# Low-rank and gate weights at full shape, and an earlier score merge, in a hybrid attention and convolution block

## The diff under test

The low-rank weights `wlr` get 128 columns and the gate weights `wg` 128 rows, the added ones zero, and `lrT` gets 128 rows; the products then have 128 x 128 weights. `wlr` is cleared by GpSimd ahead of its load, and the load now writes 32 of every 128 columns. `wlr` moves to memory that is used again after the first stage. In VectorE's part of a round, the merge of the second half of the scores comes ahead of the second pair of backward states and of the upper z gate.

```diff
-        wg = sb("wg", [32, 2, 512], BF16, side="right")
-        lrT = sb("lrT", [32, S], BF16, side="right")
-        wlr = sb("wlr", [128, KC, 32], BF16, side="right")
+        wg = sb("wg", [128, 2, 512], BF16, side="right")
+        lrT = sb("lrT", [128, S], BF16, side="right")
...
+            wlr = sb("wlr", [128, KC, 128], BF16, p1, "right")
...
-                        ins = e.matmul(ps[0:32, b, :], lhsT=wlr[:, k, :], rhs=hT[:, g, k, :], start=(k == 0), stop=(k == KC - 1))
+                        ins = e.matmul(ps[:, b, :], lhsT=wlr[:, k, :], rhs=hT[:, g, k, :], start=(k == 0), stop=(k == KC - 1))
...
-                    e.activation(out=lrT[:, g * 512:(g + 1) * 512], in_=ps[0:32, 6, :], func=AF.Copy).then_inc(free_s[6], 1)
+                    e.activation(out=lrT[:, g * 512:(g + 1) * 512], in_=ps[:, 6, :], func=AF.Copy).then_inc(free_s[6], 1)
...
                         q_decays(r)
                         k_decays(r)
+                        score_merge("A1", r - 1)
                         bwd_states("S_lo", r - 1)
                         z_gate("vz_hi", r)
-                        score_merge("A1", r - 1)
...
-                e.dma_start(out=wlr[:].rearrange("p k r -> p (k r)"), in_=w_lr_d).then_inc(s_wlr, 16)
+                e.memset(wlr[:], 0.0).then_inc(s_wlz, 1)
+                e.wait_ge(s_wlz, 1)
+                e.dma_start(out=wlr[:, :, 0:32], in_=w_lr_d.rearrange("p (k r) -> p k r", k=KC)).then_inc(s_wlr, 16)
                 e.memset(gexp[:], 1.0).then_inc(s_cst, 1)
```

More of the change, by code:

```diff
@@ L219, in build @@
         s_cst, s_ld, s_wg, s_wlr = sem("const_set"), sem("const_loaded"), sem("wg_loaded"), sem("wlr_loaded")
+        s_wlz = sem("wlr_cleared")
         s_nb, s_gexp = sem("nbias_done"), sem("gexp_done")
```

## The program it belongs to

```python
h = rmsnorm(x, norm_g)                                # (4096, 1024) per core
proj = h @ w_in                                       # 7200 columns
q, k, v, z_a, lr_f, lr_b, b_gate, c_gate, h_c, z_c = split(proj)   # lr_f, lr_b: 16 columns each
g_f = log_sigmoid(lr_f @ w_gk_f + b_gk_f) / 16.0      # gates: 16 -> 512 columns, 128 per head
g_b = log_sigmoid(lr_b @ w_gk_b + b_gk_b) / 16.0
o = gla(q, k, v, g_f, forward) + gla(q, k, v, g_b, backward, strict)   # 4 heads, dk 128, dv 256
y_a = rmsnorm(o) * gla_norm_g * silu(z_a)
y_c = b_gate * (conv3(c_gate * h_c) + conv_b) * silu(z_c)
out = rmsnorm(x + concat(y_a, y_c) @ w_out, final_g)
```

## Where the time went without the edit

| what | value |
|---|---|
| median of 3 runs | 1210.79 us (1210.4 to 1211.91) |
| the profiled execution, its own time | 1210.77 us |
| its span, slowest of 8 cores | 1208.9 us (cores 1206.6 to 1208.9) |
| granted TensorE clock of the cores | 0.995 to 0.997 |
| PE busy | 1167.5 us, 97% |
| DVE busy | 785.9 us, 65% |
| ACT busy | 694.0 us, 57% |
| POOL busy | 446.9 us, 37% |
| chain that ended last | PE 88%, DMA 3%, DVE 3%, ACT 2%, issue 2%, POOL 1% |
| low-rank products (L298), 128x32 weights | 64, 16.9 us, 411 ns each |
| gate products (L380, L382), 32x128 weights | 32 and 32, 12.3 and 11.9 us, 385 and 372 ns each |

### One profiled run, no edit

One profiled execution on the slowest core, in us unless ns is written; L12 is line 12 of the kernel. 1 busy time (PEld: TensorE's weight loads), 2 busy tenths in 40 slices (PEclk: granted clock), 3 DMA queues, 4 the chain that ended last, 5 costly groups with the idle time before them and its releaser, 6 DMA issues.

```text
span 1208.9 us, 23471 instructions; the slowest of 8 cores (1206.6 to 1208.9 us)
## 1 busy us (share of the span) xinstructions
PE 1167.5 (97%) x6384; PEld 573.6 (47%) x6384; DVE 785.9 (65%) x1313; ACT 694.0 (57%) x1549; POOL 446.9 (37%) x682
## 2 busy tenths in 40 slices
PE   4799999999999999999999999999999999999996
PEld 2344544444555444455544445545444455554442
DVE  4477767776677777567677776666776755554332
ACT  5678647774555677655557775556777634333221
POOL 3033342335555323475552235555242423220000
PEclk9999999999999999999999999999999999999998
DMA  9456314303333101082421004536263646777762
GB/s 233 119 137 149 95 26 85 70 19 67 83 88 66 49 36 53 9 123 88 81 58 49 36 36 58 108 113 175 84 131 106 163 155 212 223 231 232 231 210 87
DMA packets 64814, 132.19 MB, mean 109 GB/s; under 512 B 5776, under 2 KB 38704, under 8 KB 64432
## 3 DMA queue, kind: packets, MB, share of 16 engines
q1 hardware_dynamic: 49600, 97.04, 26.2%
q0 software_dynamic: 15088, 33.66, 15.7%
HBM read 101.41 MB, written 46.14 MB: 122 GB/s over the span
## 4 chain that ended last, share of the span: by engine, by line
PE 88%; DMA 3%; DVE 3%; ACT 2%; issue 2%; POOL 1%; SPq 0%; DVEq 0%; ACTq 0%; POOLq 0%
PE ps L286 33%; PE ps L356 18%; PE ps L409 17%; PE ps L395 4%; PE ps L389 4%; DMA wc<-w_cv 2%; PE ps L442 1%; PE ps L452 1%; PE ps L328 1%; PE ps L333 1%; PE ps L298 1%; PE ps L500 1%; PE ps L331 1%; DMA xt<-x 1%; PE ps L312 1%
## 5 line engine op out<-in xcount | busy, mean ns | idle before, releaser
L286 PE MATMUL ps<-hT,wc 128*128 128x512 bf16 x2048 | 464.3, 379 | 6.5 <-DMA wc<-w_cv 6.5
L286 PEld LDWEIGHTS ps<-hT,wc 128*128 128x128 bf16 x2048 | 198.1, 98 | 223.2 <-issue 11.7
L409 PE MATMUL ps<-whd,hT 128*128 128x512 bf16 x1024 | 231.5, 379 | 0.1
L356 PE MATMUL ps<-wo,yt 128*128 128x512 bf16 x896 | 204.3, 379 | 0.1
L1105 POOL TENSOR_SCALAR sf<-T,Dall 128x256 bf16<-128x256 f32 x124 | 114.3, 922 | 193.6 <-DVE T L885 180.1
L409 PEld LDWEIGHTS ps<-whd,hT 128*128 128x128 bf16 x1024 | 97.5, 98 | 115.9 <-issue 9.0
L1097 POOL TENSOR_SCALAR sbs<-T,Dall 128x256 bf16<-128x256 f32 x124 | 113.3, 925 | 68.3 <-DVE T L859 66.6
L356 PEld LDWEIGHTS ps<-wo,yt 128*128 128x128 bf16 x896 | 87.5, 98 | 98.4 <-issue 0.3
L1069 POOL TENSOR_TENSOR yc<-t,sgz 128x512 bf16<-128x512 f32 x64 | 84.2, 1315 | 123.6 <-DVE t L751 123.6
L735 DVE TENSOR_TENSOR sgz<-ps,sgz 128x512 f32<-128x512 f32 x64 | 44.3, 692 | 115.8 <-ACT sgz L571 115.8
L549 ACT ACTIVATE junk_o<-ps 128x256 bf16<-128x256 f32 x128 | 48.7, 380 | 116.9 <-PE ps L333 108.9
(11 more groups left out here) (105 smaller groups left out, 1839.2 us busy)
## 6 DMA issues: line engine op xcount, KB each, us to landing
xt<-x SPq DMA_DIRECT2D x32, 512.0 KB, 8.8
x<-x SPq DMA_DIRECT2D x32, 512.0 KB, 6.6
out<-r POOLq DMA_DIRECT2D x32, 512.0 KB, 5.3
t_scratch<-t2r SPq DMA_DIRECT2D x24, 512.0 KB, 2.7
t2r<-t_scratch SPq DMA_DIRECT2D x24, 512.0 KB, 4.9
wc<-w_cv POOLq DMA_DIRECT2D x32, 256.0 KB, 7.2
yT_scratch<-yc SPq DMA_DIRECT2D x64, 128.0 KB, 2.2
yt<-yT_scratch SPq DMA_DIRECT2D x16, 512.0 KB, 7.9
```

The costliest lines, as they stand in the source:

```text
L286: ins = e.matmul(ps[:, b, :], lhsT=wc[c % 2][:, part, k, :], rhs=hT[:, g, k, :], start=(k == 0), stop=(k == KC - 1))
L356: ins = e.matmul(ps[:, b, :], lhsT=lhsT, rhs=wo[:, wo_at(c), half * 512:(half + 1) * 512], start=(c == 8), stop=(c == 7))
L409: ins = e.matmul(ps[:, b + j, :], lhsT=hT[:, group_of(r), k, tt * 128:(tt + 1) * 128], rhs=whd[:, k, 256:768], start=(k == 0), stop=(k == ...
```

## Forecast, written ahead of the run

TensorE was taken to bound the kernel in the reverse sweep; closing gaps gives 8.4 us at most, 6.7 us if the z gate binds, against 0.5 us for the start. Expected 1203.8 us, 8 times in 10 between 1201.5 and 1208.0.

## Measured

The edit hardly moved the run time (-0.46%).

The change takes 1205.02 us (median) where the kernel before takes 1210.84 us in the same comparison: 5.8 us less, a ratio of 0.9954 with a 95% interval of 0.994 to 0.9967. The medians in this document are over all runs, some of which fell in a slower state of the chip (one of the six here, 1300.69 us); the ratios are of fast runs alone, and without the slow runs no median moves by more than 0.24 us.

The account below looks back on a forecast made before the run.

Parts of the forecast that it names:

- the smaller gain that the prediction considered: Whole kernel: 6.7 us, if the z gate binds in the 28 rounds inside the heads and 1.7 us stay behind.
- all the gaps closed: Gate products and low-rank groups: 32 x 0.22 + 7 x 0.19 = 8.4 us at most.
- The gaps: TensorE entering and leaving narrow shapes: 0.22 us lost per pair of gate products, 0.19 us per low-rank group.
- The limit on the rounds: Reverse sweep: z gate, ending at 459.24, frees the next v/z product's bank; gates start 0.16 us earlier, not 0.22.
- The merge: Between a round's two gate products: the second waits for the score merge, 0.05 of the 0.22 us lost.
- The allowance for the start: Kernel start: low-rank weights cleared, then loaded in pieces of 32 numbers beside VectorE's constant load; 0.5 us allowed, an estimate.

## Review

### Why the prediction was right in direction and range, and which term was off

The time was forecast at 1203.8 us, between 1201.5 and 1208.0; it is 1205.02 us, 5.8 us less than before. The main cause of the gain is the one forecast: at 128 x 128 the low-rank and gate products no longer leave a gap where TensorE enters and leaves the narrow shape. Full shape alone, with the merge of the scores at its old place, took 1206.2 us, 4.7 us below the kernel before; the earlier merge alone took 1210.21 us for 1210.91 us. The forecast is not the sum of its terms: with the smaller gain that the prediction considered, 6.7 us, and its 0.5 us for the start they give 1204.6 us, with all the gaps closed 1202.9 us, and 1203.8 us lies between the two.

**The gaps were sized rightly.** The prediction read 0.22 us lost around each pair of gate products from the distance between the v/z products around them: 4.12 us, where eighteen products at the pitch of 0.216 us make 3.90 us. After the change that distance is 3.89 us. It read 0.19 us lost around each low-rank group; 0.20 us came back (3.65 us to 3.45 us), 1.4 us over the seven groups that it counted (the first of the eight stands among transposes). The first stage as a whole became 2.0 us shorter in the median of the cores; the other 0.6 us is within what weight loads make the cores differ by. The Trainium skill, TensorEngine Tiling (Array Packing), section Tiling Modes, says that a change of tiling mode, not merely of tile, drains TensorE. The trace agrees in kind: about 0.09 us at each crossing (with the early merge alone the v/z product follows the second gate product at 0.31 us where the pitch is 0.216 us), and products of 32 rows that follow each other start at 0.23 us. That it is a drain, no run shows.

**The limit on the rounds was the step that failed.** A round is one group of 512 tokens in the reverse sweep of a head, eight to a head. As the limit on the gain there, the prediction saw the z gate, now behind the merge on VectorE: if it held the next v/z product, 0.16 us of the 0.22 us would still come out of each of the 28 rounds inside the heads, so 4.5 us or more from them. The z gate held nothing: the v/z product starts 0.22 us behind the second gate product, the plain pitch. What holds the round lies later in it: ScalarE takes the gates through Exp and Ln, VectorE runs two sums of 1.2 us each and only then copies the keys out of the bank that the first state product needs. That product comes 6.46 to 6.47 us after the gate product before the change, after it, with full shape alone and with the early merge alone. TensorE was ready for it 0.03 us early before the change and 0.18 us early after it. So only 0.10 us of each inner round came out (12.41 to 12.31 us), the part of the gap that lies ahead of the gate product; the first two rounds gave nothing from the second head on (10.8 us, and 12.9 to 13.2 us, both before and after), and the four sweeps became 2.2 us shorter. With the second sum left out, a copy of 0.40 us in its place, the wait vanished, inner rounds fell to 12.12 us, and the whole change took 1199.65 us; the same copy in the kernel before brought only 1.9 us. In the sweeps the change was thus worth 5.1 us with the short sum and 2.2 us with the full one: about 3 us of the expected gain turned into a wait for the key copies.

**The merge was priced in the wrong place.** The prediction gave it 0.05 us in each round, the wait of the second gate product. That wait is real and goes away with the merge alone (0.23 us between the gate products for 0.27 us), but the round does not shorten, since the key copies are as late as ever. What the earlier merge does bring, about 1.0 us at either shape, lies mostly behind the last round of a head, where the next scores need its bank: in the last head the first state product comes 14.98 us after the last gate product for 15.37 us.

**The allowance for the start was not needed.** The prediction set 0.5 us against clearing the low-rank weights and loading them in small pieces. VectorE's wait for its constants ended at 8.45 us for 8.42 us, and over the eight cores within the range of before.

The errors had opposite signs. The rounds inside the heads brought 2.2 us for 4.5 us or more; the start cost nothing for 0.5 us, the first stage became 0.6 us shorter than its low-rank groups explain, and the stretches between the heads and behind the last one brought 1.1 us for the 0.9 us of four pairs of gate products. Those 1.1 us are not the gaps alone: with full shape alone the stretches brought 0.3 us (0.6 us between the heads, less 0.3 us lost at the end), and 0.8 us came with the earlier merge. That the total came out only 1.2 us off is partly luck: the limit that the prediction had named was the wrong one.

### What to carry to other kernels

Where TensorE bounds a kernel, look at the start-to-start distance around every product whose weights are narrower than 128 x 128: widening with zeros streamed the same columns here and took the gaps away, at the price of some memory and one clearing. Before a gap's width is counted as gain, follow the path from the product behind it through the other engines to the next product that needs a bank back, and compare its length with TensorE's own: where such a path has no spare (here 0.03 us), only the gap that lies outside it comes out of the loop. Waits about as short as the overlap of two products (here 0.16 us) stood in no list of waits, and were found only from starts and the pitch.

### What was not expected of the hardware

Where the shape changes, the weights were loaded only when their product could start. In the inner rounds of the kernel before, the load of the first gate product, 32 rows behind 128, starts with its product (both at 459.12 us in one of them), and so does the load of the v/z product behind the pair (459.69 us). At full shape the load of the first gate product starts at 455.36 us, 0.21 us ahead of its product at 455.57 us, beneath the v/z product in front of it. It is not the 32 rows as such: with the early merge alone, the second 32-row product behind the first has its load 0.22 us ahead (median of the inner rounds). The Trainium skill, TensorE: Matmul & The Clock Gate, section Step-by-step: what each phase is for, says that TensorE pulls a weight load ahead of running products where the row groups don't conflict or the background weight buffer is the target; the traces show it between products of one shape, and not at the step between 128 rows and 32.

The kernels with widened weights need 0.2 to 0.3 us more at the very end. From the start of VectorE's last instruction to the end of the program pass 9.15 to 9.32 us in the three kernels with narrow weights (before, early merge alone, before with the short sum) and 9.44 to 9.54 us in the three with widened ones, over all eight cores of each. That instruction takes 1.28 us in both, so the difference lies behind it, in the last store and the end of the program; its cause was not sought.
